# Attention weights as differences of value rows, with the causal mask set by GpSimd on the keep rows

## The chip, the core and the metric

The kernel runs on one core of a Trainium2 chip. TensorE multiplies matrices into the eight banks of PSUM, VectorE and ScalarE read and write PSUM and SBUF, GpSimd reads and writes SBUF only, and SyncE issues transfers (ScalarE and GpSimd issue some too). Each engine works through its own instructions in order, and waits on semaphores where the code says so. The metric is the time of one execution on the device, in microseconds (us).

## What is computed

One layer over 512 prompt rows and 32 sample rows of width 1024: a norm, one input projection into five blocks of 512 columns (gv, u for a gated MLP; q, k, v for attention with 8 heads of 64), an output projection, a residual, and a mixture of 16 experts. The part that the change touches is the attention:

```python
def stick_breaking(q, k, v, q_pos, k_pos):
    z = jnp.einsum('bqhd,bshd->bhqs', q, k).astype(jnp.float32) * (SB_HEAD_DIM ** -0.5)
    causal = k_pos[None, :] < q_pos[:, None]
    log_beta = jax.nn.log_sigmoid(z)
    log_keep = jnp.where(causal, log_beta - z, 0.0)
    rest = lax.cumsum(log_keep, axis=3, reverse=True) - log_keep
    w = jnp.where(causal, jnp.exp(log_beta + rest), 0.0)
    return jnp.einsum('bhqs,bshd->bqhd', w.astype(v.dtype), v)
```

With keep = sigmoid(-z) and L(s) the product of keep over the causal positions from s on, a weight is w(s) = sigmoid(z(s)) L(s + 1), which is also L(s + 1) - L(s).

## The kernel before

The order of work on each engine is written out by hand. Five projections run on TensorE one after the other (blocks gv, u, q, k, v), each in two halves, over four tiles of 128 prompt rows and one of 32 sample rows (t = 0 to 4). ScalarE splits each weight unit of 1 MB into a high part and VectorE into a low part; SyncE loads the units in order (`load_unit`, L357), three in flight. Unit 12 (the first half of the second column block of w_out) waits for the end of the v projection, unit 13 for the first half of the output projection, and the expert weights (L397 on) come behind unit 13.

Attention goes in 14 units. Units 0 and 1 are the sample rows; units 2 to 13 are (j, r), j a pair of heads and r = 1, 2, 0 in turn: r = 1 is the third query tile against 384 keys, r = 2 the second and the first (256 and 128 keys), r = 0 the fourth (512 keys), each for two heads side by side. "A triple" is r = 1, 2, 0. For a unit:

- `scores` on TensorE: z into two banks, and the causal mask added as a product of an identity with `maskneg` (L1624, L1629);
- `sticks` on ScalarE: `keep` = sigmoid(-z) and `stick` = sigmoid(z), two passes over the banks (L783, L784);
- `weigh` on VectorE: a scan from the right over `keep` into `left` (L1110; `ends` starts each row block at one), and the product of `stick` and `left` (L1112);
- `turn_weights` on TensorE: transposes the weights into banks 2 and 7 (L1647); `spread_out` on ScalarE copies them to SBUF (L797); `values` on TensorE multiplies them with the value rows `v_sb` (L1685).

TensorE's order in the loop is scores of unit i + 3, transposition of unit i, values of unit i - 1. Ahead of the loop stand the transpositions of the gated-MLP rows (`turn_gm`, L1473), whose results VectorE (`gm_lo`, L1200) and ScalarE take from two banks in turn: the last one waits until VectorE has taken the third, which on VectorE stands behind the scan of unit 2. Then come the scores of unit 5, the transposition of unit 2 and the sample's values (L1666, L1671), which need all gated-MLP rows taken. Behind the loop TensorE goes into the output projection (L1501 to L1503), in which the last unit is woven.

ScalarE evicts each value tile into `v_sb` (L823) and issues its store to the outputs (L849); between the second and third tile it does the sigmoids of the two sample units (L774 to L777). GpSimd has nothing to do from 130.7 us to 204.6 us.

Of the kernel before, what the change touches and what calls it, by code (L numbers as in the profile page):

```python
# [34 lines left out]
def trunk_step(nc, x_prompt, x_sample, cache_k, cache_v, norm1_g, w_in, gm_v_norm_g, gm_w_s, gm_b_s,  # L35
# [33 lines left out]
    WIDTH = (4 * P, 3 * P, 3 * P + 1)  # L69
    SEGMENTS = (((3, 0),), ((2, 0),), ((1, 0), (0, 2 * P + 1)))  # L70
# [7 lines left out]
    with ExitStack() as ctx:  # L78
# [62 lines left out]
        maskneg = sb("maskneg", [P, P + 1], BF16, stack=mix)  # L141
        ends = [sb(f"ends{r}", [P, 2 * (WIDTH[r] + 1)], BF16, stack=mix) for r in range(3)]
        own_keep = sb("own_keep", [P, 2, DEC + 1], stack=mix)
        keep = [sb("keep0", [P, 2 * (WIDTH[0] + 1)], stack=mix)]
        ws = ckT[:, :, 0:P]
        st_k = ExitStack()
        keep += [sb(f"keep{r}", [P, 2 * (WIDTH[r] + 1)], stack=st_k) for r in (1, 2)]
# [11 lines left out]
        left = sb("left", [P, 2 * (CB + 1)], stack=st_b)  # L159
        stick = [sb(f"stick{i}", [P, 2 * (CB + 1)], stack=st_b) for i in range(3)]  # L160
# [44 lines left out]
        ld_g1, ld_ws, ld_gvb, ld_bs = sem("ld_g1"), sem("ld_ws"), sem("ld_gvb"), sem("ld_bs")  # L205
        ld_qg, ld_kg, ld_wr, ld_br = sem("ld_qg"), sem("ld_kg"), sem("ld_wr"), sem("ld_br")
# [19 lines left out]
        st_out, v_out = sem("st_out"), sem("v_out")  # L226
        gm_tr, gmT_hi, gmT_lo = sem("gm_tr"), sem("gmT_hi"), sem("gmT_lo")
        z_ok, keep_ok, stick_ok, w_ok = sem("z_ok"), sem("keep_ok"), sem("stick_ok"), sem("w_ok")
# [63 lines left out]
        W_PITCH = [w + 1 for w in WIDTH]  # L292
# [32 lines left out]
        K_STORED = [16 * sum(m % 2 == i for m in range(NT, 2 * NT)) for i in range(2)]  # L325
        PC_IDENT, PC_MASK, PC_ENDS, PC_R = 1, 2, 3, 5
# [12 lines left out]
        def _(sp_):  # L339
# [35 lines left out]
            sp_.dma_start(gvb[:, :], gm_v_norm_g.broadcast_to([P, CB])).then_inc(ld_gvb, 16)  # L375
            for a in range(2):
                sp_.dma_start(qg_col[a * HD:(a + 1) * HD, :], q_norm_g.rearrange("l d -> d l"), allow_slow_non_contiguous=True)\
                   .then_inc(ld_qg, 16)
            for a in range(2):
                sp_.dma_start(kg_col[a * HD:(a + 1) * HD, :], k_norm_g.rearrange("l d -> d l"), allow_slow_non_contiguous=True)\  # L380
                   .then_inc(ld_kg, 16)
            sp_.dma_start(kg[:, :], k_norm_g.broadcast_to([P, HD])).then_inc(ld_kg, 16)
            sp_.dma_start(bs_col[:, :], gm_b_s[0].rearrange("g t -> t g"), allow_slow_non_contiguous=True).then_inc(ld_bs, 16)
# [7 lines left out]
            for n in range(3, U_ALL):  # L391
                load_unit(n)
# [11 lines left out]
            def moe_loads(r):  # L404
                u0 = 3 * E * r

                def raw_free(m):

                    if isinstance(r, int) and isinstance(m, int) and m < NRAW:
                        if m < 6:  # L410
# [3 lines left out]
                            sp_.wait_ge(v_out, 16 * NT)  # L414
# [72 lines left out]
        def _(pool):  # L487
# [31 lines left out]
            link(pool.affine_select(out=maskneg[:, 0:P], in_=maskneg[:, 0:P], compare_op=ALU.is_gt, fill=NEG, base=0,  # L519
                                    pattern=[[-1, P]], channel_multiplier=1))  # L520
            pool.memset(maskneg[:, P:P + 1], -NEG).then_inc(pc, 1)
            pool.memset(own_keep[:, :, :], 0.0)
            pool.memset(stick[2][:, :], 0.0)
            for r in range(3):
                pool.memset(keep[r][:, :], 0.0)
                link(pool.memset(ends[r][:, :], 0.0))
                for a in range(2):
                    for t, c0 in SEGMENTS[r]:
                        end = a * W_PITCH[r] + c0 + (t + 1) * P
# [24 lines left out]
            pool.wait_ge(ld_qg, 32)  # L554
            pool.tensor_scalar(qg_col[:, :], qg_col[:, :], HD ** -0.5, 0.0, ALU.mult, ALU.add).then_inc(qg_ok, 1)
            for m in range(2 * NT):
# [8 lines left out]
                               g2_col[:, :].rearrange("p (k a) -> p k a", a=1).broadcast_to([P, KC, NE]), ALU.mult).then_inc(wr_ok, 1)  # L565
            pool.wait_ge(w_used, NU)
# [124 lines left out]
            pool.wait_ge(v_out, 16 * NT)  # L691
# [5 lines left out]
        def _(act):  # L697
# [63 lines left out]
            def sticks(i):  # L761

                j, r = UNITS[i]
                b_ = stick[i % 3]
# [3 lines left out]
                if i >= 4:  # L768
                    act.wait_ge(w_ok, i - 2)
                if i >= 3:  # L770
                    act.wait_ge(w_tr, 2 * (i - 2))
                if j == "s":
                    z, own, k0 = z_of(i, r), bank[7][:, 2 * DEC * r:2 * DEC * r + DEC], r * W_PITCH[0]
                    act.activation(keep[0][:, k0:k0 + CB], z[:, :], ACT.Sigmoid, scale=-1.0)  # L774
                    act.activation(own_keep[:, r, 0:DEC], own, ACT.Sigmoid, scale=-1.0).then_inc(keep_ok, 1)
                    act.activation(b_[:, 0:CB], z[:, :], ACT.Sigmoid)
# [249 lines left out]
        def _(dve):  # L1026
# [904 lines left out]
```

## Time and profile before

| | us |
|---|---|
| median of three runs | 465.74 (463.6 to 469.25) |
| the profiled execution | 467.0 |
| its span, first to last instruction | 465.2 |
| TensorE busy | 402.8 (87%) |
| VectorE busy | 291.2 (63%) |
| ScalarE busy | 256.0 (55%) |
| GpSimd busy | 119.2 (26%) |

The rows below are from the profiled execution; times count from the start of its span. A row of a timeline is start, duration, engine, line, operation, what is written and read, a count, and in brackets the idle time ahead with what ended it. Matmuls are pipelined: what one costs in a row of matmuls is read from start to start. ACT is ScalarE, DVE VectorE, PE TensorE, POOL GpSimd, SP SyncE; a q behind a name is that engine's transfers.

### The profile page before, as it was taken

To read this page: it belongs to the slowest core of one execution; us is meant where nothing else is said; L and a number is where in the kernel's file an instruction comes from. 1 tells how busy PE (TensorE), PEld (TensorE's weight loads), DVE (VectorE), ACT (ScalarE), POOL (GpSimd) and SP (SyncE) were. 2 spreads that over 40 slices of the span, in tenths; PEclk is the share of its full clock that TensorE was granted. 3 is DMA by queue.
4 is the path that set the end of the run, shared out by engine and by line. 5 is a ranking of instruction groups with operands and counts; after the bars stand their busy time and mean duration, and the time that the engine had idled before them with its cause. 6 is when DMAs were issued, how large, how long until landed. Compare 5 with 4: busy or idle time off the path is not lost.

```text
span 465.2 us, 7414 instructions
## 1 busy us (share of the span) xinstructions
PE 402.8 (87%) x2662; PEld 306.9 (66%) x2662; DVE 291.2 (63%) x393; ACT 256.0 (55%) x355; POOL 119.2 (26%) x176
## 2 busy tenths in 40 slices
PE   4999999999999799799998635999999999978800
PEld 3887787888876576578886524777777777646500
DVE  3526633526562799923301275799999999868664
ACT  4657222354534879521357740788788878666400
POOL 0375100340520000001337533122232223200631
PEclk9999999999999899999998955999999999999955
DMA  7965302222241400017922596899999999999668
GB/s 234 281 180 188 96 2 92 90 92 92 113 162 48 142 2 2 1 46 266 411 100 92 155 389 207 256 349 338 296 325 303 297 317 355 305 323 352 188 199 306
DMA packets 39908, 92.95 MB, mean 200 GB/s; under 512 B 12080, under 2 KB 12080, under 8 KB 39872
## 3 DMA queue, kind: packets, MB, share of 16 engines
q1 hardware_dynamic: 30800, 69.87, 45.2%
q0 software_dynamic: 5088, 16.06, 10.5%
q10 hardware_dynamic: 3984, 6.56, 4.0%
q8 instruction: 20, 0.33, 0.3%
q14 instruction: 16, 0.13, 0.1%
HBM read 81.27 MB, written 13.04 MB: 203 GB/s over the span
## 4 chain that ended last, share of the span: by engine, by line
PE 41%; DMA 20%; DVE 9%; ACT 6%; issue 4%; POOL 2%; SPq 1%; ACTq 1%; POOLq 0%; DVEq 0%
PE bank L1501 12%; PE bank L1503 11%; PE bank L1502 11%; DMA raw<-in_w_up_dram 8%; DMA raw<-in_w_down_dram 6%; DVE left L1110 4%; DVE stick L1112 2%; ACT xn L918 2%; DMA raw<-expert_rows,early_y 2%; DMA normed_tokens<-xn 2%; PE bank L1473 1%; PE bank L1528 1%; DMA xs<-normed_tokens,idx_cur 1%; DVE wlo L1373 1%; PE bank L1824 1%
## 5 line engine op out<-in xcount | busy, mean ns | idle before, releaser
L1373 DVE TENSOR_TENSOR wlo<-raw,whi 128x2048 fp32r<-128x2048 f32 x47 | 107.4, 2286 | 12.6 <-ACT whi L951 12.5
L1501 PE MATMUL bank<-whi,xT_hi 128*128 128x512 f32 x224 | 92.9, 415 | 1.3 <-DVE wlo L1049 1.3
L951 ACT ACTIVATE whi<-raw 128x2048 fp32r<-128x2048 f32 x45 | 86.1, 1913 | 11.0 <-DMA raw<-in_w_up_dram 6.7
L1502 PE MATMUL bank<-wlo,xT_hi 128*128 128x512 f32 x224 | 88.4, 395 | 0.0
L1503 PE MATMUL bank<-whi,xT_lo 128*128 128x512 f32 x224 | 88.4, 394 | 0.0
L1501 PE MATMUL bank<-whi,xsT_hi 128*96 128x512 f32 x128 | 52.6, 411 | 4.0 <-DVE xsT_lo L1379 3.3
L1503 PE MATMUL bank<-whi,xsT_lo 128*96 128x512 f32 x128 | 51.1, 399 | 0.0
L1502 PE MATMUL bank<-wlo,xsT_hi 128*96 128x512 f32 x128 | 51.0, 399 | 0.0
L1501 PEld LDWEIGHTS bank<-whi,xT_hi 128*128 128x128 f32 x224 | 42.6, 190 | 11.2 <-issue 3.5
L1503 PEld LDWEIGHTS bank<-whi,xT_lo 128*128 128x128 f32 x224 | 42.6, 190 | 9.5
L1502 PEld LDWEIGHTS bank<-wlo,xT_hi 128*128 128x128 f32 x224 | 42.8, 191 | 7.5
L1049 DVE SCALAR_TENSOR_TENSOR wlo<-raw,g_col,whi 128x512 fp32r<-128x512 f32 x40 | 27.9, 753 | 27.7 <-ACT whi L711 20.9
L711 ACT ACTIVATE whi<-raw,g_col 128x512 fp32r<-128x512 f32 x36 | 23.0, 710 | 22.6 <-PE bank L1528 19.0
L1501 PEld LDWEIGHTS bank<-whi,xsT_hi 128*96 128x96 f32 x128 | 21.1, 165 | 13.1 <-DVE wlo L1373 3.3
L1501 PE MATMUL bank<-whi,aT_hi 128*96 128x512 f32 x64 | 26.3, 411 | 2.9 <-DVE aT_lo L1389 2.9
L959 ACT ACTIVATE xsT_hi<-bank 128x384 fp32r<-128x384 f32 x32 | 14.0, 488 | 24.5 <-PE bank L1824 24.3
L1503 PEld LDWEIGHTS bank<-whi,xsT_lo 128*96 128x96 f32 x128 | 21.1, 165 | 9.3
L1502 PEld LDWEIGHTS bank<-wlo,xsT_hi 128*96 128x96 f32 x128 | 21.2, 166 | 7.8
L1502 PE MATMUL bank<-wlo,aT_hi 128*96 128x512 f32 x64 | 25.1, 393 | 0.0
L1503 PE MATMUL bank<-whi,aT_lo 128*96 128x512 f32 x64 | 25.1, 392 | 0.0
L637 POOL DMA_DIRECT2D expert_rows<-yout x16 | 8.6, 539 | 64.2 <-DVE yout L1397 53.4
L504 POOL TENSOR_SCALAR ssq<-ssq 128x1 f32<-128x1 f32 (+3 forms) x20 | 4.1, 203 | 79.2 <-DVE ssq L1118 59.0
(210 smaller groups left out, 672.9 us busy)
## 6 DMA issues: line engine op xcount, KB each, us to landing
raw<-in_w_gate_dram SPq DMA_DIRECT2D x32, 512.0 KB, 5.7
raw<-in_w_up_dram SPq DMA_DIRECT2D x32, 512.0 KB, 7.8
raw<-in_w_down_dram SPq DMA_DIRECT2D x32, 512.0 KB, 6.7
raw<-in_w_in_dram SPq DMA_DIRECT2D x9, 1024.0 KB, 5.4
expert_rows<-yout POOLq DMA_DIRECT2D x16, 384.0 KB, 6.8
raw<-in_w_out_dram SPq DMA_DIRECT2D x4, 1024.0 KB, 5.1
x_sb<-in_x_prompt_dram SPq DMA_DIRECT2D x8, 256.0 KB, 6.2
normed_tokens<-xn ACTq DMA_DIRECT2D x4, 512.0 KB, 5.5
```

The source lines that it names most:

```text
L637: pool.dma_start(y_dram[bass.ds(r * SLOTS + i * CAP, CAP), :], yout[p][:, :]).then_inc(y_st[p], 16)
L711: ins = act.activation(whi[n % 2][:, c], raw[n % 3][:, c], ACT.Copy, scale=g1_col[:, kk:kk + 1])
L918: act.activation(by_chunk.rearrange("p (c q) -> p c q", c=KC), xn2[t][0:p, :].rearrange("p (q c) -> p c q", c=KC), ACT.Copy, scale=rstd[0: ...
L951: act.activation(whi[SPLIT_OF[m3]][:, :], eraw[slot][:, :], ACT.Copy).then_inc(m_hi, 1)
L959: act.activation(xsT_hi[p][:, 4 * b:4 * b + 4, :].rearrange("p k n -> p (k n)"), bank[5 + b][:, 0:4 * CAP], ACT.Copy).then_inc(xsT_hi_ok, 1)
L1049: return dve.scalar_tensor_tensor(out=dst, in0=src, scalar=g1_col[:, kk:kk + 1], in1=hi.bitcast(F32), op0=ALU.mult, op1=ALU.subtract)
L1110: link(dve.tensor_tensor_scan(left[:, n::-1], k_[:, n::-1], e_[:, n::-1], 0.0, ALU.mult, ALU.add))
L1112: dve.tensor_tensor(b_[:, 0:n], b_[:, 0:n], left[:, 1:n + 1], ALU.mult).then_inc(w_ok, 1)
L1373: dve.tensor_tensor(wlo[SPLIT_OF[m3]][:, :], eraw[slot][:, :], whi[SPLIT_OF[m3]][:, :].bitcast(F32), ALU.subtract).then_inc(m_lo, 1)
L1501: pe.matmul(acc, x_hi, w_hi, start=start, stop=False)
L1502: pe.matmul(acc, x_hi, w_lo, start=False, stop=False)
L1503: return pe.matmul(acc, x_lo, w_hi, start=False, stop=stop)
```

## The change

The weights are no longer formed. Summed by parts, the output is the sum over s of (1 - L(s)) (v(s) - v(s - 1)). So VectorE's product goes and the scan's result is transposed as it is; the copy out of PSUM becomes 1 - x (`spread_out`); and the value rows are replaced in place by their differences. For these SyncE copies each value tile one row down, into one of two buffers `v_above` (rows 0 to 111, rows 112 to 126, and the last row of the tile ahead), and GpSimd subtracts. The subtraction of tile t waits for the copies of t and of t + 1 and for the store of tile t; the copies of tile t wait, from the third on, for the subtraction of tile t - 2. SyncE's copies stand between units 11 and 12 of the weights. The second sigmoid goes. The causal mask of the prompt units is set on the keep rows by GpSimd (`mask`: ones beyond the diagonal, zero in the block's last column), behind the four subtractions in its queue, and the scan waits for it. For the sample's units the product becomes a difference L(s + 1) - L(s), and their mask stays as it was.

```diff
-            for n in range(3, U_ALL):
+            for n in range(3, 2 * NB + 2):
+                load_unit(n)
+            for t in range(NT - 1):
+                sp_.wait_ge(v_ok, t + 1)
+                if t >= 2:
+                    sp_.wait_ge(dv_ok, t - 1)
+                for a, n in ((0, SHIFTED), (SHIFTED, P - 1)):
+                    sp_.dma_start(v_above[t % 2][1 + a:1 + n, :], v_sb[a:n, t, :]).then_inc(ld_va[t % 2], 16)
+                if t:
+                    sp_.dma_start(v_above[t % 2][0:1, :], v_sb[P - 1:P, t - 1, :]).then_inc(ld_va[t % 2], 16)
+            for n in range(2 * NB + 2, U_ALL):
                 load_unit(n)
...
+            link(pool.memset(v_above[0][0:1, :], 0.0))
+            for t in range(NT - 1):
+                pool.wait_ge(ld_va[t % 2], LD_VA[t])
+                if t < NT - 2:
+                    pool.wait_ge(ld_va[(t + 1) % 2], LD_VA[t + 1])
+                pool.wait_ge(v_out[t % 2], 16 * (t // 2 + 1))
+                pool.tensor_tensor(v_sb[:, t, :], v_sb[:, t, :], v_above[t % 2][:, :], ALU.subtract).then_inc(dv_ok, 1)
+
+            def mask(i):
+
+                _, r = UNITS[i]
+                k2 = keep[r][:, :].rearrange("p (a n) -> p a n", a=2)
+                pool.wait_ge(keep_ok, i + 1)
+                for t, c0 in SEGMENTS[r]:
+                    c = slice(c0 + t * P, c0 + (t + 1) * P - 1)
+                    link(pool.affine_select(out=k2[:, :, c], in_=k2[:, :, c], compare_op=ALU.is_gt, fill=1.0, base=0,
+                                            pattern=[[0, 2], [-1, P - 1]], channel_multiplier=1))
+                    ins = pool.memset(k2[:, :, c.stop:c.stop + 1], 0.0)
+                ins.then_inc(mask_ok, 1)
+
+            for i in range(2, NU):
+                mask(i)
             pool.wait_ge(w_used, NU)
...
-                act.activation(k2, z, ACT.Sigmoid, scale=-1.0).then_inc(keep_ok, 1)
-                act.activation(b2, z, ACT.Sigmoid).then_inc(stick_ok, 1)
+                act.activation(keep[r][:, :].rearrange("p (a n) -> p a n", a=2), banks[:, b0:b0 + 2, 0:w], ACT.Sigmoid,
+                               scale=-1.0).then_inc(keep_ok, 1)
...
+                        act.activation(spread[i % 2][0:p, a, 0:n], TURNED[a][0:p, 0:n], ACT.Copy, scale=-1.0, bias=1.0)\
+                           .then_inc(wT_ok, 1)
...
-                        act.dma_start(dst.rearrange("t h d -> t (h d)"), v_sb[0:p, t, :]).then_inc(v_out, 16)
+                        if t >= 2:
+                            act.wait_ge(v_out[t % 2], 16 * (t // 2))
+                        act.dma_start(dst.rearrange("t h d -> t (h d)"), v_sb[0:p, t, :]).then_inc(v_out[t % 2], 16)
...
-                    n = 2 * W_PITCH[r] - 1
-                    link(dve.tensor_tensor_scan(left[:, n::-1], k_[:, n::-1], e_[:, n::-1], 0.0, ALU.mult, ALU.add))
-                dve.wait_ge(stick_ok, i + 1)
-                dve.tensor_tensor(b_[:, 0:n], b_[:, 0:n], left[:, 1:n + 1], ALU.mult).then_inc(w_ok, 1)
+                n = 2 * WIDTH[r]
+                dve.tensor_tensor_scan(left_[:, n - 1::-1], keep[r][:, n - 1::-1], e_[:, n:0:-1], 0.0, ALU.mult, ALU.add)\
+                   .then_inc(left_ok, 1)
...
-                for t, c0 in SEGMENTS[r]:
-                    n = P + (r == 2 and c0 == 0)
-                    for a in range(2):
-                        mm = pe.matmul(z_of(i, a)[:, c0 + t * P:c0 + t * P + n], identb[:, :], maskneg[:, 0:n], start=False, stop=True,
-                                       skip_group_check=True)
...
                 pe.wait_ge(wT_ok, 2 * (i + 1))
                 if r == 1 and j >= 1:
                     pe.wait_ge(sbT_lo, j)
+                if i == 2:
+                    pe.wait_ge(dv_ok, NT - 1)
```

How the order moves on two engines. VectorE before, from the last gated-MLP work of the sample units on (the scan is printed as SCALAR_TENSOR_TENSOR there; what an instruction waits for stands in brackets):

```order
L1200 TENSOR_TENSOR xT_lo<-bank,xT_hi 128x4x128 [waits gmT_hi] x2
L1110 SCALAR_TENSOR_TENSOR left<-keep1,ends1 128x770 [waits w_ok,keep_ok]
L1112 TENSOR_TENSOR stick2<-stick2,left 128x769 [waits stick_ok,dve_chain]
L1200 TENSOR_TENSOR xT_lo<-bank,xT_hi 128x4x128 [waits gmT_hi] x2
L1197 COPY xT_s<-bank 128x128 [waits gm_tr]
L1110 SCALAR_TENSOR_TENSOR left<-keep2,ends2 128x772 [waits w_ok,keep_ok]
L1112 TENSOR_TENSOR stick0<-stick0,left 128x771 [waits stick_ok,dve_chain]
L1110 SCALAR_TENSOR_TENSOR left<-keep0,ends0 128x1026 [waits w_ok,keep_ok]
```

The same place on VectorE in the changed kernel:

```order
L1236 TENSOR_TENSOR xT_lo<-bank,xT_hi 128x4x128 [waits gmT_hi] x2
L1149 SCALAR_TENSOR_TENSOR left2<-keep1,ends1 128x768 [waits mask_ok]
L1236 TENSOR_TENSOR xT_lo<-bank,xT_hi 128x4x128 [waits gmT_hi] x2
L1233 COPY xT_s<-bank 128x128 [waits gm_tr]
L1149 SCALAR_TENSOR_TENSOR left0<-keep2,ends2 128x768 [waits w_tr,mask_ok]
L1149 SCALAR_TENSOR_TENSOR left1<-keep0,ends0 128x1024 [waits w_tr,mask_ok]
```

The products are gone, and each scan waits for GpSimd's mask where it waited for ScalarE's keep rows; the third and fourth gated-MLP evictions still stand behind the first prompt scan. GpSimd in the changed kernel, from its last work of the input stage on:

```order
L578 TENSOR_TENSOR wr<-wr,g2_col 128x160 [waits ld_g2c,ld_wr]
L580 MEMSET v_above0 1x512
L586 TENSOR_TENSOR v_sb<-v_sb,v_above0 128x512 [waits ld_va1,v_out0,ld_va0,pool_chain]
L586 TENSOR_TENSOR v_sb<-v_sb,v_above1 128x512 [waits v_out1,ld_va0,ld_va1]
L586 TENSOR_TENSOR v_sb<-v_sb,v_above0 128x512 [waits v_out0,ld_va1,ld_va0]
L586 TENSOR_TENSOR v_sb<-v_sb,v_above1 128x512 [waits v_out1,ld_va1]
L595 AFFINE_SELECT keep1<-keep1 128x2x127 [waits keep_ok]
L597 MEMSET keep1 128x2 [waits pool_chain]
L595 AFFINE_SELECT keep2<-keep2 128x2x127 [waits keep_ok]
L597 MEMSET keep2 128x2 [waits pool_chain]
L595 AFFINE_SELECT keep2<-keep2 128x2x127
L597 MEMSET keep2 128x2 [waits pool_chain]
```

Before, the transfer of norm2's gains (L567) followed the first of these rows directly. Now four subtractions and sixteen masks stand between, and the first mask stands behind the last subtraction.

## Rows read from the trace of the kernel before

**Rows 1.** Chain of waits, 130 to 230 us: start, length, engine and line.

```profile
162.31 1.68 DVE left L1110
...
192.99 0.97 DVE stick L1112
```

**Rows 2.** VectorE's instructions grouped by line and shape, 140 to 212 us.

```profile
L1110 DVE TENSOR_TENSOR_SCAN left<-keep,ends 128x1026 f32<-128x1026 f32 x4 | 9.2, 2295 | 0.4
...
L1112 DVE TENSOR_TENSOR stick<-stick,left 128x1025 f32<-128x1025 f32 x4 | 4.9, 1228 | 0.1
...
L1112 DVE TENSOR_TENSOR stick<-stick,left 128x769 f32<-128x769 f32 x4 | 3.8, 961 | 0.1
```

**Rows 3.** Timeline of VectorE, three places: start, us, engine, line, operation, tiles, idle before.

```profile
152.70 0.73 DVE L1112 TENSOR_TENSOR stick<-stick,left 128x544 f32<-128x544 f32 x1
...
157.27 1.75 DVE L1110 TENSOR_TENSOR_SCAN left<-keep,ends 128x770 f32<-128x770 f32 x1
...
160.30 0.69 DVE L1200 TENSOR_TENSOR xT_lo<-bank,xT_hi 128x512 fp32r<-128x512 f32 x1 [0.28 <-ACT xT_hi L867]
...
225.16 2.29 DVE L1039 TENSOR_TENSOR wlo<-raw,whi 128x2048 fp32r<-128x2048 f32 x1 [0.85 <-ACT whi L707]
```

**Rows 4.** Timeline of TensorE, 161 to 196 us.

```profile
161.13 0.40 PE L1473 MATMUL bank<-ident,gvn 32*128 32x32 f32 x4 [0.79 <-DVE xT_lo L1200]
...
163.19 2.06 PE L1666 MATMUL bank<-spread,cv 128*64 128x32 f32 x64
...
165.76 0.93 PE L1624 MATMUL bank<-kT,qT 64*128 64x256 f32 x8
166.61 0.40 PE L1629 MATMUL bank<-maskneg,identb 128*128 128x129 bf16 x4
166.85 0.83 PE L1647 MATMUL bank<-ident,stick 128*128 128x128 f32 x6
...
168.41 1.13 PE L1624 MATMUL bank<-kT,qT 64*128 64x512 f32 x4
...
195.61 0.50 PE L1501 MATMUL bank<-whi,xT_hi 128*128 128x512 f32 x1
```

**Rows 5.** Who waited for whom, TensorE: total, times, longest.

```profile
PE bank L1647 <- DVE stick L1112: 3.3, 4, 1.4
```

**Rows 6.** Timeline of SyncE's transfers behind the first half of the output projection.

```profile
211.57 0.37 SPq L397 DMA_DIRECT2D raw<-in_w_gate_dram  x1
```

**Rows 7.** Timeline of ScalarE around the third value tile.

```profile
148.56 0.61 ACT L776 ACTIVATE stick<-bank 128x512 f32<-128x512 f32 x1
...
149.12 0.63 ACT L774 ACTIVATE keep<-bank 128x512 f32<-128x512 f32 x1
...
150.22 0.77 ACT L823 ACTIVATE v_sb<-bank,rstd 128x512 f32<-128x512 f32 x1
```

**Rows 8.** Timeline of GpSimd, two stretches.

```profile
20.22 0.82 POOL L512 TENSOR_SCALAR_AFFINE_SELECT ckT<-ckT 128x512 f32<-128x512 f32 x1 [5.48 <-DMA ckT<-in_gm_w_s_dram]
...
28.43 0.29 POOL L519 TENSOR_SCALAR_AFFINE_SELECT maskneg<-maskneg 128x128 bf16<-128x128 bf16 x1 [0.16 <-POOL maskneg L518]
28.78 0.10 POOL L521 MEMSET maskneg<- 128x1 bf16 x1
...
216.09 1.30 POOL L572 TENSOR_TENSOR xn<-x_sb,g2b 128x512 f32<-128x512 f32 x1 [10.85 <-DVE x_sb L1225]
226.43 1.06 POOL L585 TENSOR_SCALAR ssq<-ssq 128x1 f32<-128x1 f32 x1 [9.05 <-ACT bank L901]
...
230.53 0.19 POOL L585 TENSOR_SCALAR ssq<-ssq 128x1 f32<-128x1 f32 x1 [1.64 <-ACT bank L901]
```

**Rows 9.** Transfers by line: KB each, median us from issue to landing.

```profile
out_dram<-xn ACTq DMA_DIRECT2D x4, 256.0 KB, 2.2
...
out_dram<-v_sb ACTq DMA_DIRECT2D x2, 256.0 KB, 5.4
```

**Rows 10.** Busy time by stretch: length, busy us of PE, PEld, DVE, ACT, POOL, then PEclk.

```profile
153.00:154.00 1.00, 0.24 (x1) 0.27 (x2) 0.43 (x1) 0.60 (x3) 0.00 (x0) 0.84 1.03 381
153.00:158.00 5.00, 4.24 (x25) 3.36 (x25) 2.36 (x4) 3.44 (x8) 0.00 (x0) 0.66 0.80 290
```

More of the change, by code:

```diff
@@ L140, in trunk_step @@
         identb = sb("identb", [P, P], BF16, stack=mix)
-        maskneg = sb("maskneg", [P, P + 1], BF16, stack=mix)
-        ends = [sb(f"ends{r}", [P, 2 * (WIDTH[r] + 1)], BF16, stack=mix) for r in range(3)]
+        maskneg = sb("maskneg", [P, P], BF16, stack=mix)
+        ends = [sb(f"ends{r}", [P, 1 + 2 * WIDTH[r]], BF16, stack=mix) for r in range(3)]
         own_keep = sb("own_keep", [P, 2, DEC + 1], stack=mix)
-        keep = [sb("keep0", [P, 2 * (WIDTH[0] + 1)], stack=mix)]
+        keep = [sb("keep0", [P, 2 * WIDTH[0]], stack=mix)]
         ws = ckT[:, :, 0:P]
         st_k = ExitStack()
-        keep += [sb(f"keep{r}", [P, 2 * (WIDTH[r] + 1)], stack=st_k) for r in (1, 2)]
+        keep += [sb(f"keep{r}", [P, 2 * WIDTH[r]], stack=st_k) for r in (1, 2)]
         st_a = ExitStack()
@@ L158, in trunk_step @@
         spread = [sb(f"spread{i}", [P, 2, CB], stack=st_b) for i in range(2)]
-        left = sb("left", [P, 2 * (CB + 1)], stack=st_b)
-        stick = [sb(f"stick{i}", [P, 2 * (CB + 1)], stack=st_b) for i in range(3)]
+        left = [sb(f"left{i}", [P, 2 * CB], stack=st_b) for i in range(3)]
+        v_above = [sb(f"v_above{i}", [P, CB], stack=st_b) for i in range(2)]
         st_b.close()
@@ L225, in trunk_step @@
         k_out = [sem(f"k_out{i}") for i in range(2)]
-        st_out, v_out = sem("st_out"), sem("v_out")
+        st_out, v_out = sem("st_out"), [sem(f"v_out{i}") for i in range(2)]
+        dv_ok = sem("dv_ok")
+        ld_va = [sem(f"ld_va{i}") for i in range(2)]
         gm_tr, gmT_hi, gmT_lo = sem("gm_tr"), sem("gmT_hi"), sem("gmT_lo")
-        z_ok, keep_ok, stick_ok, w_ok = sem("z_ok"), sem("keep_ok"), sem("stick_ok"), sem("w_ok")
+        z_ok, keep_ok, left_ok = sem("z_ok"), sem("keep_ok"), sem("left_ok")
+        mask_ok = sem("mask_ok")
         own_ok = sem("own_ok")
@@ L325, in trunk_step @@
         K_STORED = [16 * sum(m % 2 == i for m in range(NT, 2 * NT)) for i in range(2)]
+        V_STORED = [16 * sum(t % 2 == i for t in range(NT)) for i in range(2)]
+        SHIFTED = P - 16
+        LD_VA = (32, 48, 80, 96)
         PC_IDENT, PC_MASK, PC_ENDS, PC_R = 1, 2, 3, 5
@@ L413, in raw_free @@
                             sp_.wait_ge(st_out, 16)
-                            sp_.wait_ge(v_out, 16 * NT)
+                            for i in range(2):
+                                sp_.wait_ge(v_out[i], V_STORED[i])
                         else:
@@ L518, in _ @@
             link(pool.memset(maskneg[:, :], 0.0))
-            link(pool.affine_select(out=maskneg[:, 0:P], in_=maskneg[:, 0:P], compare_op=ALU.is_gt, fill=NEG, base=0,
+            link(pool.affine_select(out=maskneg[:, :], in_=maskneg[:, :], compare_op=ALU.is_gt, fill=NEG, base=0,
                                     pattern=[[-1, P]], channel_multiplier=1))
-            pool.memset(maskneg[:, P:P + 1], -NEG).then_inc(pc, 1)
+            pool.memset(maskneg[:, P - 1:P], -NEG).then_inc(pc, 1)
             pool.memset(own_keep[:, :, :], 0.0)
-            pool.memset(stick[2][:, :], 0.0)
             for r in range(3):
-                pool.memset(keep[r][:, :], 0.0)
                 link(pool.memset(ends[r][:, :], 0.0))
@@ L690, in _ @@
             pool.wait_ge(st_out, 16)
-            pool.wait_ge(v_out, 16 * NT)
+            for i in range(2):
+                pool.wait_ge(v_out[i], V_STORED[i])
             for i in range(2):
```

103 lines of the change are left out of this document (49 added, 54 removed).

## Prediction

> **What bounds the kernel now.** I read the chain of waits first, then the grouped instructions and the timelines of the stretch that it points to, 140 to 212 us. From 162.31 to 193.96 us the chain is VectorE alone: a scan, a multiply, the next scan [rows 1]. A scan costs 1.75 us (units r = 1 [rows 3] and, two elements longer, r = 2) or 2.30 us (r = 0), the multiply behind it 0.96 to 1.23 us [rows 2]. The reader is to see that TensorE is hardly less loaded there. Between the first scores behind the sample work (165.76 us) and the output projection (195.61 us) lie 29.85 us [rows 4], in which it waited 3.3 us in all for the products of VectorE [rows 5]. So there are two limits close together, and a gain on the first is cut off by the second.
>
> What follows the attention moves with the time at which the output projection starts. TensorE goes into the projection directly [rows 4], and SyncE issues the first expert weights only at 211.57 us, behind a wait on that projection [rows 6]; a microsecond won or lost at 195.61 us is one at the end.
>
> **What the change takes away.** (a) VectorE: the multiply of the twelve prompt units, 0.96 to 1.23 us each; in a scan-bound triple (r = 1, 2, 0) that is 2 x 0.96 + 1.23 = 3.15 us. The sample's two multiplies become two subtractions of the same shape, no difference. (b) ScalarE: the second sigmoid of each unit. For the two sample units this matters early: the second pair takes from 148.56 to 149.12 us, 0.56 us, and goes twice, so that the third value tile, evicted from 150.22 to 150.99 us [rows 7], is ready 1.1 us earlier, at 149.9. (c) TensorE: the mask matmuls. The four of an r = 2 unit take from 166.61 to 166.85 us, 0.24 us [rows 4]; two cost half. The eight units of the loop lose 3 x 0.24 + 5 x 0.12 = 1.3 us. (d) Some memsets on GpSimd behind that of 28.78 us [rows 8]: TensorE projects through that time and the chain of waits passes GpSimd nowhere near it, so I cost them at nothing; without that cover they would be worth no more than their own time.
>
> **What it adds, and what waits for it.** Three things are new, and they stand in one queue. SyncE copies each value tile one row down into v_above, in pieces of 112 and 15 rows and one row from the tile before; GpSimd subtracts the copy from the tile; and only behind the fourth subtraction, in the same in-order queue, does GpSimd begin to mask the keep rows. The first prompt scan waits for that mask. Behind that scan on VectorE stand three gmlp evictions; for the first of these waits TensorE (the last transposition of gmlp rows), then the scores of unit 5, the transposition of unit 2, the sample's values, and the whole loop. None of this had a wait on GpSimd before.
>
> The price of that chain, from rows. Each handover is 0.14 us, as from 160.99 (the end of the eviction that starts at 160.30 [rows 3]) to TensorE's 161.13 us [rows 4].
> - Value tile 2 evicted: 149.9.
> - Its three copies: an issue on SyncE takes 0.37 us [rows 6], so the third goes 0.74 us after the first. No transfer from SBUF to SBUF is in the trace. The nearest row is the 256 KB store of key rows, 2.2 us to landing with a quiet bus; with a weight load beside them the stores of value rows took 5.4 us [rows 9]. I take 2.2, since unit 12's load now goes out behind the copies, and keep 5.4 for the range. Landed: 149.9 + 0.14 + 0.74 + 2.2 = 153.0.
> - Subtraction 1: 1.30 us, as a 128x512 tensor_tensor of GpSimd takes [rows 8]. VectorE subtracts from 152.70 to 153.43 us [rows 3], and GpSimd is held while VectorE runs an instruction with two SBUF inputs: a one-column tensor_scalar took 1.06 instead of 0.19 us, starting at 226.43 and ending at 227.49 [rows 8], just as VectorE's tensor_tensor, from 225.16 on, ended at 227.45 [rows 3]. So 153.4 + 1.3 = 154.7.
> - Copies of tile 3, which wait for subtraction 1 since the buffer is one of two: + 0.14 + 0.74 + 2.2 = 157.8.
> - Subtractions 2 and 3: 160.4.
> - Mask of unit 2: affine_select over 2x127. A 128x128 one takes 0.29, a 128x512 one 0.82 us; between them 254 columns give 0.46. The link behind it is 0.16, the small memset 0.10 [rows 8]: 0.72 us, 161.1.
> - Scan of unit 2: 0.14 + 1.75 = 163.0. Gmlp eviction: 0.69 [rows 3], 163.7; handover, 163.85.
> - TensorE: from 161.13 to 163.19 us it did the last gmlp transposition, scores 5 and transposition 2, less 0.12 of masks 1.94; the sample's values from 163.19 to 165.76, 2.57 [rows 4]. That gives 168.4.
> - The clock: before, TensorE ran out of work that needs no prompt scan and waited until 161.13 us; now it waits until 163.85. In the slice 153 to 154 us of before it was busy for 0.24, and its granted clock fell; over the five slices to 158 the mean is 0.66, which is (1 - 0.66) x 5 / 0.5 = 3.4 us at the lower level, 1.2 of 2.4 GHz [rows 10]. A like stretch behind the new, longer gap costs 1.7 us: 170.1. From below it costs nothing.
>
> So the loop starts at 170.1 instead of 165.76: **4.3 us lost**. In the loop TensorE has 29.85 - 3.3 - 1.3 = 25.2 us of work, so the projection starts at 195.3.
>
> The second road to that moment is VectorE with GpSimd. A masked unit's keep rows come while the scan ahead of it runs, so its affine_select is held until that scan ends, and the next scan waits for it: 0.72 + 0.14 = 0.86 us for a unit with one triangle, 2 x 0.72 + 0.14 = 1.58 for r = 2. Units 5 to 12 have 6 x 1.75 + 2 x 2.30 = 15.1 us of scans and, the first unit's mask being done, 4 x 0.86 + 3 x 1.58 = 8.2 us of such gaps, in which the evictions of attention rows lie. Behind them come a transposition and values, 1.6 us (166.85 to 168.41 [rows 4]): 170.1 + 15.1 + 8.2 + 1.6 = 195.0. From below the gaps are nothing (masks ahead of the scans), and TensorE sets the end anyway. Both roads meet, and the later gives **195.3 us against 195.61: 0.3 us won**. That the two agree is chance, and both move with the start.
>
> The Trainium skill says of this port, in "GPSIMD Engine Reference", section Key points, that GpSimd shares its SBUF interfaces with VectorE and contends with DVE instructions that have two SBUF inputs; the held row agrees, and no row here shows a scan beside GpSimd. [...]
>
> The profiled execution took 467.0 us (span 465.2), the median of three runs is 465.74. The 0.3 us taken from the median gives **465.4 us**. A measurement of this kernel can tell about 1%, 4.7 us, from no change.
>
> **Rivals.**
> 1. The late start is half as large: the clock doesn't fall (1.7 us less), and subtraction 1 isn't held (0.4 us less). For it: four waits in the loop of before, up to 1.4 us long [rows 5], came with no fall that the rows here show. Against: the new gap is longer. 465.4 - 2.1 = 463.3, still no change.
> 2. Faster, the change does what it takes away: the loop starts as early as before. Then TensorE's 25.2 us from 165.76 end at 191.0, 4.6 us won, 461.1, the edge of 1%. For it: all transfers but the last round are early. Against: the order of GpSimd's queue, in which 2.6 us of subtractions and a landing stand ahead of the first mask. TensorE's work is a floor: VectorE's own saving (7 x 0.96 + 3 x 1.23 = 10.4 us for the ten multiplies on the chain, 455.3) can't come out.
> 3. Slower, by one mechanism: the copies. Two rounds lie in series ahead of the first mask, and each microsecond of landing counts twice. At 5.4 us they add 2 x 3.2 = 6.4 us: 471.8. It passes 1% where a landing is over 2.2 + 2.5 = 4.7 us. For it: the stores of the same tiles took that long beside other traffic, and each copy runs beside the store of its tile. Against: the 1 MB load that slowed them has moved behind the copies.
> 4. The masks don't hold the scans at all or hold them twice: at nothing the first road stays, 465.4; with 0.86 us more in each of seven gaps the second ends at 201.0, and the time is 471.1; this has a part of rival 3's chance.
>
> **How the numbers follow.** Forecast, 464 to 467.5: 0.55. Rival 1: 0.20. Rival 2 and what lies past it: 0.10. Slower by rivals 3 and 4: 0.15. Faster by over 1% is rival 2, 0.10; slower by over 1% is 0.15; within 1% the rest, 0.75. The range reaches from rival 1's lower side, 461.5, to 470.0, halfway and more to rival 3.
>
> **What would show it.** In the profile after: the scans back to back but for gaps of 0.8 to 1.6 us that GpSimd's affine_select ends; the first prompt scan at about 161.3 us instead of 157.27, released by GpSimd; the last subtraction ending near 160.4; the copies landing 2.2 us after their issue; TensorE idle up to 163.9 for over 3 us and then at the lower clock for about as long; no wait for VectorE of over 1 us in the loop; the output projection at about 195. The prediction is wrong if the fourth subtraction ends before 157 (then it is faster) or after 165 (slower), or if affine_select beside a scan takes far from 0.46 us once it is let in.

## The result and the profile after

| | before | after |
|---|---|---|
| median, runs side by side | 466.3 us (463.6 to 469.25) | 470.34 us (469.32 to 475.64) |
| ratio, 95% interval | | 1.0126 [1.0076, 1.0177] |
| profiled execution, its span | 467.0, 465.2 us | 469.32, 467.7 us |
| TensorE, VectorE, ScalarE, GpSimd busy | 402.8, 291.2, 256.0, 119.2 us | 403.4, 279.0, 245.8, 130.6 us |
| output projection starts | 195.61 us [rows 4] | 200.24 us |

The change made the kernel slower, by 1.3% here and by 0.5% when it was run again on another chip (1.0052 [1.0007, 1.0097]); the forecast was 465.4 us and no change, and 470.34 lies just outside its range. (Disturbed executions are left out of every ratio, not of the medians, and where the profiled execution was itself a disturbed one, as for the kernels with a star in the table of experiments, it is read only up to the projection, and for the spread of what follows.) VectorE and ScalarE lost the work they were to lose, 12.2 and 10.2 us, and the projection starts 4.6 us later all the same.

TensorE's timeline of the changed kernel, in the columns of [rows 4]:

```profile
157.31 0.60 PE L1509 MATMUL bank<-ident,gvn 128*128 128x128 f32 x4
165.18 0.60 PE L1509 MATMUL bank<-ident,gvn 32*128 32x32 f32 x4 [7.27 <-DVE xT_lo L1236]
165.72 1.65 PE L1660 MATMUL bank<-kT,qT 64*128 64x384 f32 x4
...
168.77 3.63 PE L1697 MATMUL bank<-spread,cv 128*64 128x32 f32 x64
...
173.32 1.65 PE L1660 MATMUL bank<-kT,qT 64*128 64x256 f32 x8
...
200.24 0.50 PE L1537 MATMUL bank<-whi,xT_hi 128*128 128x512 f32 x1
```

Two things are to be seen. TensorE stood idle for 7.27 us ahead of the last gated-MLP transposition, which starts at 165.18 instead of 161.13 us. And each row behind it is nearly twice as long as before: the sample values 3.63 instead of 2.06 us, the first scores of the loop 1.65 instead of 0.93 [rows 4]. The busy time by stretch says why; its columns are those of [rows 10], PEclk the third from the right:

```profile
158.00:160.00 2.00, 0.00 (x0) 0.00 (x0) 0.00 (x0) 1.53 (x3) 0.56 (x1) 1.00 0.24 35
160.00:161.00 1.00, 0.00 (x0) 0.00 (x0) 0.00 (x0) 0.00 (x0) 1.00 (x2) 0.87 0.80 305
161.00:165.00 4.00, 0.00 (x0) 0.00 (x0) 2.51 (x3) 0.00 (x0) 3.82 (x8) 0.50 0.46 178
165.00:177.00 12.00, 11.82 (x114) 9.52 (x116) 6.30 (x7) 2.58 (x6) 0.84 (x4) 0.50 0.01 1
177.00:178.00 1.00, 1.00 (x12) 0.67 (x10) 0.52 (x1) 0.68 (x1) 0.18 (x1) 0.60 0.03 8
178.00:200.00 22.00, 22.00 (x214) 15.43 (x216) 15.88 (x10) 14.78 (x27) 6.76 (x22) 1.00 0.01 2
```

The granted clock fell to the lower level, 1.2 GHz, during the gap and stayed there through 12.6 us of work without a pause, to 177.8 us ((1 - 0.60) / 0.5 = 0.8 of the slice from 177 on). From 178 us on TensorE is never idle: the loop is bound by it alone.

What TensorE waited for is the queue on GpSimd. Its timeline, then VectorE's (the first prompt scan, then two of the loop), then SyncE's:

```profile
154.05 1.28 POOL L586 TENSOR_TENSOR v_sb<-v_sb,v_above 128x512 f32<-128x512 f32 x1 [6.36 <-DMA out_dram<-v_sb]
159.44 2.48 POOL L586 TENSOR_TENSOR v_sb<-v_sb,v_above 128x512 f32<-128x512 f32 x2 [4.11 <-issue]
161.87 0.41 POOL L595 TENSOR_SCALAR_AFFINE_SELECT keep<-keep 128x254 f32<-128x254 f32 x1
...
163.00 1.66 POOL L595 TENSOR_SCALAR_AFFINE_SELECT keep<-keep 128x254 f32<-128x254 f32 x1
```

```profile
162.49 1.97 DVE L1149 TENSOR_TENSOR_SCAN left<-keep,ends 128x768 f32<-128x768 f32 x1 [6.94 <-POOL keep L597]
...
187.92 1.76 DVE L1149 TENSOR_TENSOR_SCAN left<-keep,ends 128x768 f32<-128x768 f32 x1 [0.96 <-POOL keep L597]
190.45 2.29 DVE L1149 TENSOR_TENSOR_SCAN left<-keep,ends 128x1024 f32<-128x1024 f32 x1 [0.77 <-POOL keep L597]
```

```profile
149.91 1.39 SPq L403 DMA_DIRECT2D v_above<-v_sb  x2
151.34 0.55 SPq L405 DMA_DIRECT2D v_above<-v_sb  x1
155.40 2.19 SPq L403 DMA_DIRECT2D v_above<-v_sb  x2
157.64 0.56 SPq L405 DMA_DIRECT2D v_above<-v_sb  x1
```

The chain is the one that the prediction drew: copies, second subtraction, copies of tile 3, two subtractions, mask, scan. The copies landed, by the medians, 1.9 to 2.8 us after their issue (transfers by line, KB and us to landing):

```profile
v_above<-v_sb SPq DMA_DIRECT2D x4, 224.0 KB, 2.8
v_above<-v_sb SPq DMA_DIRECT2D x4, 30.0 KB, 2.5
v_above<-v_sb SPq DMA_DIRECT2D x3, 2.0 KB, 1.9
```

But they took longer to issue: the third goes out 1.43 us and, for tile 3, 2.24 us after the first.

The projection moved by 4.6 us and the span by 2.5: the issues of expert weights, from 216.21 to 418.94 us, take 202.7 us here, and in the profile of before 206.5 (from 211.57 [rows 6] to 418.03). In the other profiles of this study that time lies between 201.0 and 209.6 us. Single times differ by as much, so I read causes at the projection, and effects on the time from medians and ratios.

```profile
216.21 0.93 SPq L412 DMA_DIRECT2D raw<-in_w_gate_dram  x1
...
418.94 3.53 SPq L416 DMA_DIRECT2D raw<-in_w_down_dram  x4
```

### The profile page after: what moved, and what is told of

Its sections match the earlier page's. It is cut to its first block, busy times and chain, and to the rows that moved or that the text cites. A ratio compares the mean times of both kernels' runs of the same rounds, so it can differ in the third digit from the quotient of the medians.

```text
span 467.7 us, 7376 instructions
## 1 busy us (share of the span) xinstructions
PE 403.4 (86%) x2630; PEld 307.0 (66%) x2630; DVE 279.0 (60%) x381; ACT 245.8 (53%) x339; POOL 130.6 (28%) x209
## 4 chain that ended last, share of the span: by engine, by line
PE 26%; DMA 25%; ACT 4%; issue 4%; POOL 2%; DVE 2%; SPq 1%; ACTq 0%; POOLq 0%
DMA raw<-in_w_up_dram 13%; DMA raw<-in_w_down_dram 7%; PE bank L1537 6%; PE bank L1539 5%; PE bank L1538 5%; PE bank L1678 3%; PE bank L1718 2%; PE bank L1660 2%; ACT xn L954 2%; DMA normed_tokens<-xn 2%; DMA raw<-expert_rows,early_y 2%; DMA xs<-normed_tokens,idx_cur 1%; DMA expert_rows<-yout 1%; SPq L412 1%; ACT whi L987 1%
## 5 line engine op out<-in xcount | busy, mean ns | idle before, releaser
L1149 DVE TENSOR_TENSOR_SCAN left<-keep,ends 128x768 f32<-128x768 f32 (+1 forms) x12 | 23.3, 1949 | 15.6 <-POOL keep L597 15.6
## 6 DMA issues: line engine op xcount, KB each, us to landing
x_sb<-in_x_prompt_dram SPq DMA_DIRECT2D x8, 256.0 KB, 6.1
```

The source lines that it names most:

```text
L1149: dve.tensor_tensor_scan(left_[:, n - 1::-1], keep[r][:, n - 1::-1], e_[:, n:0:-1], 0.0, ALU.mult, ALU.add)\
```

## The experiments

The theory: the first mask stands behind all four subtractions in GpSimd's queue; that empties TensorE, and most of the loss is the clock that stays low afterwards (theory A). The rival: the loss lies in the late start alone, or in masks and scans that hold one another in the loop (B).

| kernel | median us | ratio to before, 95% | TensorE idle just before it resumed | work at the lower clock, 158 to 182 us | projection |
|---|---|---|---|---|---|
| the change | 470.34 | 1.0126 [1.0076, 1.0177] | 7.3 | 12.6 | 200.24 |
| the same, second chip * | 468.85 | 1.0052 [1.0007, 1.0097] | | | |
| masks 2 to 4 first * | 463.17 | 0.9862 [0.9770, 0.9954] | 2.1 | | |
| mask on TensorE | 459.21 | 0.9755 [0.9662, 0.9849] | none | none | 188.77 |
| the same again | 460.18 | 0.9896 [0.9821, 0.9970] | none | none | 188.85 |
| 24 filler products | 481.15 | 1.0253 [1.0173, 1.0334] | filled | none | 208.83 |
| 7 filler products | 468.02 | 1.0038 [0.9999, 1.0077] | filled | none | 194.47 |
| the same again * | 467.87 | 1.0023 [0.9967, 1.0079] | filled | none | 194.56 |
| a buffer for each copy * | 467.10 | 1.0018 [0.9967, 1.0069] | 4.7 | | |
| mask 2 early | 462.12 | 0.9915 [0.9870, 0.9960] | none, 1.8 later | 3.4 | 190.72 |
| mask on TensorE, gap put in | 469.21 | 1.0046 [0.9999, 1.0094] | 4.4 | 12.6 | 198.95 |
| the same again | 467.00 | 0.9969 [0.9931, 1.0007] | 6.1 | 4.0 | 196.83 |
| that gap filled | 465.04 | 0.9980 [0.9939, 1.0021] | filled | none | 193.60 |
| masks between | 458.22 | 0.9837 [0.9761, 0.9913] | none | none | 187.59 |

**Masks first.** Masks of units 2 to 4 stand ahead of the last two subtractions.

```diff
-            for t in range(NT - 1):
+            def value_rows(t):
...
+            value_rows(0)
+            value_rows(1)
...
-            for i in range(2, NU):
+            for i in range(2, 5):
+                mask(i)
+            value_rows(2)
+            value_rows(3)
+            for i in range(5, NU):
                 mask(i)
```

> Theory A: the first mask's place behind the last two subtractions in GpSimd's queue leaves TensorE idle for 7.3 us (157.9 to 165.18 us), its granted clock falls and stays at the lower level to 177.4 us, which costs 6.1 us more. Here the masks of units 2 to 4 stand ahead of the subtractions of tiles 2 and 3. The second subtraction ends at 155.3 us, so the mask of unit 2 ends at 155.9, the first prompt scan starts at 156.0 instead of 162.49, TensorE has no gap of over 2 us, the granted clock stays at 1.00 from 158 us on, the loop starts near 163.1 and the output projection at 188 to 190 instead of 200.23: 457 to 460 us. Theory B: the cost lies in the loop, where GpSimd and VectorE hold one another (masks of 0.53 to 0.96 us instead of 0.41, a gap ahead of scans) and the copies delay other work. Then the earlier start is eaten up by longer gaps ahead of scans in the loop, and the time is 466 to 470 us.

463.17 us by the median, faster than before; the ratio, 0.9862 with an interval 2% wide, doesn't tell the expected 457 to 460 us from this. But the profile isn't the expected one: the second subtraction still stood ahead of the first mask, and came only at 155.81 us here, so TensorE still had a gap:

```profile
155.81 1.27 POOL L586 TENSOR_TENSOR v_sb<-v_sb,v_above 128x512 f32<-128x512 f32 x1 [7.75 <-issue]
```

```profile
160.35 0.40 PE L1516 MATMUL bank<-ident,gvn 32*128 32x32 f32 x4 [2.11 <-DVE xT_lo L1243]
```

The first scan starts at 157.65 us instead of 162.49, with the same instructions in another order: the order in GpSimd's queue is what kept it waiting.

**Mask on TensorE.** The value rows stay differences; the mask products of before come back, GpSimd's masks go.

```diff
-            for i in range(2, NU):
-                mask(i)
...
-                if j == "s":
-                    dve.wait_ge(keep_ok, i + 1)
-                else:
-                    dve.wait_ge(mask_ok, i - 1)
+                dve.wait_ge(keep_ok, i + 1)
...
+                for t, c0 in SEGMENTS[r]:
+                    for a in range(2):
+                        mm = pe.matmul(z_of(i, a)[:, c0 + t * P:c0 + (t + 1) * P], identb[:, :], maskneg[:, :], start=False, stop=True,
+                                       skip_group_check=True)
```

> Difference rows as in the changed kernel, but the causal mask goes back to TensorE (a product with the identity added to the scores) and GpSimd masks nothing. Theory A: the first scan no longer stands behind GpSimd's queue and starts at about 155.2 us; the clock stays high; TensorE carries 1.3 us of mask products more; the projection starts at 189 to 191 us: 458 to 461 us. Theory B (masks beside scans cost in the loop): here nothing holds the scans either, so this one would be faster than the kernel with the masks first by more than 2 us; by A the two lie within 2 us of each other, since TensorE is the bound of the loop with either mask.

> The kernel with difference rows and the mask on TensorE again, beside the best order of masks on GpSimd. It carries 1.3 us of mask products in the loop that the other doesn't have, so by theory A it is 0 to 1.5 us behind it: 458 to 460 us, projection at 188.5 to 189.5. If masks on GpSimd cost of themselves in the loop, it is ahead by 2 us or more.

459.21 and 460.18 us. The first prompt scan starts at 155.87 us, TensorE runs through, and the projection starts 6.8 us earlier than before:

```profile
155.87 1.75 DVE L1131 TENSOR_TENSOR_SCAN left<-keep,ends 128x768 f32<-128x768 f32 x1
```

```profile
162.98 0.92 PE L1642 MATMUL bank<-kT,qT 64*128 64x256 f32 x8
...
188.77 0.50 PE L1519 MATMUL bank<-whi,xT_hi 128*128 128x512 f32 x1
```

The copies and the subtractions are all still there; by themselves they are not what cost.

**A gap put in.** The kernel with the mask on TensorE has no gap. One wait gives it one:

```diff
+            pe.wait_ge(dv_ok, NT - 1)
             turn_gm(4)
```

> The kernel with the mask on TensorE, in which TensorE had no gap there (459.2 us), with one wait added: the last transposition of gated-MLP rows waits for the fourth subtraction (163.0 us there), which makes TensorE idle from 158.4 to about 163.2 us. Theory A: the granted clock falls during or behind the gap and stays low for 10 us or more of work, so the projection moves by the gap and some 5 to 6 us for the clock, from 188.77 to 198.5 to 199.8: 468 to 471 us. Rival: only the gap counts, projection at 193.6: 463 to 465 us.

> The kernel with the mask on TensorE and a gap of 4.4 to 4.8 us in TensorE, again, as the yardstick for the next: projection near 199, 467 to 470 us.

469.21 and 467.00 us against 459 to 460: this one wait costs 7 to 10 us by the medians (0.7 to 2.9% by the ratios, which were taken on different chips), though TensorE resumes only 4.7 to 6.5 us later (its scores of unit 5 at 163.42 and 165.17 instead of 158.69 us). The two profiles of this same kernel, the first and then the second, with one row of the busy time by stretch each:

```profile
162.86 0.63 PE L1491 MATMUL bank<-ident,gvn 32*128 32x32 f32 x4 [4.38 <-POOL v_sb L585]
...
169.00:175.00 6.00, 6.00 (x62) 5.14 (x62) 2.05 (x2) 2.39 (x5) 0.00 (x0) 0.50 0.00 0
```

```profile
164.61 0.63 PE L1491 MATMUL bank<-ident,gvn 32*128 32x32 f32 x4 [6.12 <-POOL v_sb L585]
...
169.00:175.00 6.00, 6.00 (x108) 4.65 (x105) 2.94 (x4) 3.14 (x6) 0.00 (x0) 1.00 0.02 4
```

Behind the shorter gap the clock was low up to 175.5 us (its slice from 175 to 176 us has 0.75), 12.6 us of work; behind the longer one up to 168.6 (168 to 169 us has 0.68), 4.0 us of work. The price of the clock at the projection is not a matter of the gap's length here: it is some 2 us in one execution and some 6 in another. That is why the one with the longer gap reached the projection 2.1 us earlier (196.83 against 198.95).

**The gap filled.** 24, then 7 products stand in the changed kernel's gap, and 5 in the gap put in.

```diff
             turn_gm(3)
+            pe.wait_ge(keep_ok, 4)
+            for n in range(7):
+                pe.matmul(bank[5][:, :], qT[0:HD, 0, 0:P], kT[0:HD, 0, 0:SEQ], start=True, stop=True, skip_group_check=True)
             turn_gm(4)
```

> The changed kernel with 24 products of 64x128 by 512 columns in TensorE's gap (from about 159.3 us, when the keep rows of unit 4 are there, into a bank that the scores of unit 5 write afterwards; their result is not used). The chain through copies, subtractions and masks is untouched, so TensorE's real work resumes at the same 165.2 us; only the idle time ahead of it is filled. Theory A: the lower clock after the gap is what costs 6.1 us, so the granted clock is near 1.00 from 165 us on, the loop starts at 169.5 instead of 173.32, the projection at 194.5 to 196, and the time is 464 to 466 us. Rival: the late start is the cost and the clock matters little (1.7 us as predicted): 468.5 to 470.

Badly sized: 24 products were to fill some 6 us, but one took 0.87, so the filler itself put TensorE 14 us behind. Even so the projection came only 8.6 us later (208.83) than in the changed kernel.

```profile
158.61 20.86 PE L1753 MATMUL bank<-kT,qT 64*128 64x512 f32 x48
179.41 0.43 PE L1509 MATMUL bank<-ident,gvn 32*128 32x32 f32 x4
```

> The changed kernel with 7 products (0.87 us each, as the 24 of the run with the long filler took 20.86 us) in TensorE's gap, 6.1 us from 158.6 to 164.7 us; their result is not used. The real work resumes at 165.2 to 165.5 us as in the changed kernel. Theory A: the clock's stretch at the lower level, not the late start, is what took the last 6 us; without it sample values start at 167, the loop at 169.5 (from the run with the long filler: 4.6 us behind the restart) and the projection at 194.3 (24.84 us of loop there) instead of 200.23, so about 464, no slower than before. Rival: the granted clock falls all the same, or the loop is bound by VectorE and GpSimd, and the projection starts at 198 or later: 468 to 470.

```profile
158.50 6.27 PE L1753 MATMUL bank<-kT,qT 64*128 64x512 f32 x14
165.08 0.40 PE L1509 MATMUL bank<-ident,gvn 32*128 32x32 f32 x4 [0.31 <-DVE xT_lo L1236]
...
169.63 0.92 PE L1660 MATMUL bank<-kT,qT 64*128 64x256 f32 x8
...
194.47 0.50 PE L1537 MATMUL bank<-whi,xT_hi 128*128 128x512 f32 x1
```

```profile
165.00:177.00 12.00, 11.92 (x160) 8.80 (x162) 8.51 (x8) 5.57 (x11) 3.26 (x10) 1.00 0.01 2
```

This parts the clock from the late start. TensorE resumes at 165.08 us, 0.1 us from the changed kernel's 165.18, with the granted clock at 1.00 (0.50 in the same stretch of the changed kernel); the loop starts at 169.63 instead of 173.32 us and the projection 5.8 us earlier. The median, though, is only 2.3 us lower, and so I ran both again on one chip:

> The changed kernel again, beside the one with 7 filler products on the same chip. Theory A, with 6 us for the clock: 469 to 471 us, projection near 200.2. It serves as the yardstick for the run with filler that follows: the projection moved by 5.8 us there while the time moved by 2.3 us, and it is open whether the filler's gain is lost behind the projection (in the expert stage, where transfers run at a share of 0.95 to 1.0) or whether the profiled expert stage of the changed kernel happened to be short (its issues of expert weights run from 216.21 to 418.94 us, 202.7 us; the kernel before has 206.5).

> The changed kernel with 7 filler products again. If the expert stage only varies from execution to execution (202.7 to 208.3 us in nine profiles so far), the medians differ by about what the projection differs by: 4.5 to 6 us below the changed kernel, 464 to 466. If the gain is given back in the expert stage, the difference stays at 2 to 3 us, 467 to 468, and the profile's expert issues again span 206 us or more against 203 to 204 of the changed kernel.

468.85 and 467.87 us. The profile of the filler repeats (projection 194.56), and the difference at the end is small again: the ratios, 1.0052 and 1.0023, have intervals that overlap. Part of this may follow from what the gap put in showed: an execution of the changed kernel need not lose the 5.8 us of the profiled one. The filler tried there:

> The same with 5 filler products in the gap (4.4 us from 158.4; results not used). TensorE resumes at the same time, 162.9 to 163.3 us, but with the clock up: projection 193.2 to 194 instead of 198.95. If a microsecond of clock is one at the end, the time is 5 to 6 us below that of the empty gap, 463 to 465. If filler products cost something of themselves behind the projection (2 to 3 us, as in the changed kernel with 7 of them), it is 466 to 467.5.

465.04 against 467.00 us for the empty gap on the same chip, projection 193.60 as expected: 2 us by the medians, nothing by the ratios (0.9980 filled, 0.9969 empty). At the end the clock is therefore worth less than the profiled 6 us, and no pair of these runs shows a price of it there that is clear of noise. The kernels with 7 fillers stay 2 to 3 us longer than their projection lets one expect (194.5 against 195.61 before, yet a ratio of 1.002 to 1.004). In the profiles without a star the issues of expert weights take 206.65 to 207.90 us with fillers (three) and 200.97 to 206.46 without (eight, the kernel before among them); whether the filler lengthens that stage or chance does, the runs don't settle.

**A buffer for each copy.** The copies of tiles 2 and 3 go into the halves of a third buffer (the last of the scan's three `left`, not yet in use; that part of the edit is left out below) and wait for no subtraction.

```diff
-                if t >= 2:
-                    sp_.wait_ge(dv_ok, t - 1)
```

> The changed kernel with a buffer of its own for the copy of each value tile, so that the copies of tiles 2 and 3 no longer wait for a subtraction; the order on GpSimd stays, masks behind all four subtractions. Theory A: the copies of tile 3 land at about 155.5 instead of 159.4 us, the fourth subtraction ends at 158 to 159 instead of 161.9, the first prompt scan starts near 159, TensorE resumes at 161 to 162 after a gap of 3 to 4 us. If the clock then falls for as long as before, the gain is these 3 to 4 us alone: 466 to 467; if the shorter gap costs less of the clock: 460 to 464. Rival B (the round of copies was hidden by the stores of the value rows, which each subtraction waits for too): no more than 1 us, 469 to 470.

467.10 us (ratio 1.0018). The last two subtractions start at 157.58 instead of 159.44 us and TensorE resumes 1.8 us earlier: the second round of copies cost that much and no more, the order on GpSimd the rest.

```profile
157.58 2.50 POOL L585 TENSOR_TENSOR v_sb<-v_sb,left 128x512 f32<-128x512 f32 x2 [1.48 <-issue]
```

**Mask 2 early, and masks between.** First the mask of unit 2 ahead of the second subtraction too. Then 0, mask 2, 1, mask 3, 2, 3 and the other masks, with the copies of tile 3 in a free tile of gated-MLP rows:

```diff
-                if t >= 2:
-                    sp_.wait_ge(dv_ok, t - 1)
+                if t == 2:
+                    sp_.wait_ge(dv_ok, 1)
+                if t == 3:
+                    sp_.wait_ge(gm_tr, 1)
...
+            value_rows(0)
+            mask(2)
+            value_rows(1)
+            mask(3)
+            value_rows(2)
+            value_rows(3)
-            for i in range(2, NU):
+            for i in range(4, NU):
                 mask(i)
```

> As the kernel with the masks of units 2 to 4 ahead of the last two subtractions, but the mask of unit 2 also stands ahead of the second subtraction, which waits for a store until 154 to 156 us. Then the first prompt scan is held by nothing on GpSimd and starts at 155.5 to 156.2, TensorE has no idle time of over 1.2 us between 153 and 170 us. Theory A: the granted clock stays at 1.00 there, the loop starts at 162.5 to 163.2 and the projection at 187.3 to 188.5, that is 456 to 459 us, level with the kernel that masks on TensorE (459.2). Rival: masks on GpSimd cost of themselves in the loop, and it comes out 3 us or more above that kernel, at 462 to 465, with the clock at 1.00.

> The masks of units 2 and 3 stand between the subtractions (0, mask 2, 1, mask 3, 2, 3, the rest), and the copies of tile 3 go into the first tile of gated-MLP rows, which is free once it is transposed, instead of waiting for the second subtraction. In the kernel with the mask of unit 2 early TensorE waited 1.83 us for the last subtraction (to 165.95 us) and the granted clock fell once more, for some 3.5 us. Here the subtractions should end by 161 us, with no such wait: loop start 162 to 163, projection 187 to 188.5, clock 1.00 throughout, 457 to 459 us (that kernel: 190.72 and 462.1). Rival: the subtractions are held by scans all the same and end after 163 us; then the projection is at 189 to 191 and the time 460 to 462.

The first gave 462.12 us: no gap where it had been, but a new one, since TensorE's first prompt values waited for the last subtraction, which scans had held, and the clock fell for 3.4 us:

```profile
165.95 0.88 PE L1726 MATMUL bank<-spread,v_sb 128*64 128x128 f32 x12 [1.83 <-POOL v_sb L586]
...
167.00:171.00 4.00, 4.00 (x22) 2.24 (x22) 3.10 (x2) 1.10 (x3) 1.65 (x2) 0.57 0.00 0
```

The second gave 458.22 us, 1.6% faster than before, with the whole change in it:

```profile
158.42 1.27 POOL L592 TENSOR_TENSOR v_sb<-v_sb,v_above 128x512 f32<-128x512 f32 x1
159.65 2.72 POOL L592 TENSOR_TENSOR v_sb<-v_sb,gvn 128x512 f32<-128x512 f32 x1
...
162.75 0.92 PE L1672 MATMUL bank<-kT,qT 64*128 64x256 f32 x8
...
187.59 0.50 PE L1549 MATMUL bank<-whi,xT_hi 128*128 128x512 f32 x1
```

It is level with the mask on TensorE: masks on GpSimd cost nothing that shows in the loop (24.84 us here, 25.79 with the mask products), where they do hold scans (the 0.77 and 0.96 us above) but VectorE has the time. Rival B falls as far as the loop goes. What it says of the late start holds: of the 12.65 us by which the changed kernel's profile is behind this one at the projection (200.24 against 187.59), 7.0 are TensorE's later restart (165.18 against 158.20) and 5.7 the clock (35.06 us from restart to projection with the gap empty, 29.39 with it filled). At the end only the late start is clear of noise: with the gap filled the kernel still takes 1.0023 of the time before, and with masks between 0.9837, on the same chip. Theory A is right on the queue; its claim that the clock is most of the loss is not borne out.

## Why the prediction missed

Its road was the right one, and it failed in the clock term. "A like stretch behind the new, longer gap costs 1.7 us", read from a stretch of 3.4 us before the change, had a bound from below ("it costs nothing") and none from above; the profiled execution lost 5.8 us by it (the projection with the gap filled against the gap empty, 194.47 and 200.24). A row for a wider bound was at hand: in the kernel before the mean clock is 0.50 from 270 to 280 us, in the routing, though TensorE is busy for only 2.85 of these 10 us. The stretch is also no fixed number, so a single price with a range on one side was wrong in kind: 2 to 6 us was to be carried.

A second step is not borne out: "a microsecond won or lost at 195.61 us is one at the end". The first expert weights do go out 16.0 us behind the start of the projection in every profile, but from there on the time varies by more than what was at stake, and filling the gap moved the projection by 5.8 us and the median by 1 to 2.3. Why, stays open. None of the signs that were named for being wrong came: the fourth subtraction ended at 161.92, between 157 and 165, and a mask that is let in took 0.41 us. They looked at GpSimd's queue and its masks, and none at the clock.

Term by term, forecast and the profile after:

- Value tile 2 evicted: 149.9; 149.88. Second subtraction ends: 154.7; 155.33. It was released by a transfer, not by VectorE's subtraction, which had ended at 153.28.
- Copies of tile 3: landing was sized right, the issue was not. SyncE's 0.37 us each came from weight loads; of the copies of tiles 2 and 3 the 112-row and the one-row ones take 0.52 to 0.56 us, the 15-row ones 0.86 and 1.63. The third was to go 0.74 us after the first and went 2.24 after it. The last subtraction ends at 161.92 instead of 160.4.
- Mask 0.59 instead of 0.72 us, the scan 1.97 instead of 1.75 beside GpSimd. TensorE resumes at 165.18 instead of 163.85: 1.3 us of the miss.
- From there to the loop 4.55 us at the full clock (filler run) where 4.5 was forecast; the loop 24.84 where 25.2 was.
- Sum: 195.3 + 1.3 + (5.8 - 1.7) - 0.4 = 200.3; measured 200.24.

Of the rivals, the third (slow landings) didn't come; the copies' price was in the issue. That its 471.8 us and the fourth's 471.1 lie near the measured 470.34 is luck. In the fourth, masks do hold scans about once, and TensorE hides it. The second, the loop starting as early as before, is what the change gives once GpSimd's queue is in another order: 458.22 us, even below its 461.1, as the loop then starts 3.0 us earlier than before.

"GPSIMD Engine Reference" of the Trainium skill, section Key points, has GpSimd share its SBUF interfaces with VectorE, in contention with instructions of two SBUF inputs. For a scan, which the rows of before didn't show beside GpSimd, these agree: a mask that takes 0.41 us took 1.66, and a subtraction 2.72 instead of 1.27.

## What to carry to other kernels

When work moves to an engine that was idle, look at what its in-order queue already holds at that moment, and put the piece that another engine waits for first: here nearly the same instructions in two orders gave 470 and 458 us (462 with the order alone changed; in the 458 the last tile's copies also wait for no subtraction). An idle gap of the busiest engine can have two prices, its length and, as in these traces, a slower clock behind it; bound the second from both sides, by the shortest and the longest stretch at the lower clock in the trace. What this change took away was worth nothing until the gap was closed.

## What was not expected of the hardware

The clock stayed at the lower level through 12.6 us of work without a pause, and in two executions of one kernel for 4.0 and 12.6 us, with the shorter stretch behind the longer gap. A copy of 15 rows took SyncE longer to issue (up to 1.63 us) than one of 112 rows (0.52 to 0.53). A 64-row fp32 product of 512 columns took 0.87 us.
